# One layer of a hybrid decoder with 32 experts: an expert's tokens are gathered already transposed, by matmuls with the tokens as weights

## The chip, the cores and the metric

The kernel is written in Bass, with every wait and every instruction placed by hand, and runs on one core of a Trainium2 chip. The metric is the device time of one execution in microseconds, lower is better. TensorE (PE), VectorE (DVE), ScalarE (ACT), GpSimd (POOL) and SyncE (SP) each run their own list in order and meet at semaphores. SP issues nearly all DMAs here.

## The reference, cut to what matters

A layer gets 256 prompt tokens and 64 sample tokens (T = 320, three tiles of 128, 128 and 64 tokens) of width 1024, everything in fp32. It computes a sliding-window attention and a gated linear attention, merges them into h, and ends in a mixture of experts, where each token goes to 4 of 32 experts:

```python
def expert_mlp(x, w1, b1, w2, b2):
    u = x @ w1 + b1
    x_glu = jnp.minimum(u[..., ::2], SWIGLU_LIMIT)
    x_lin = jnp.clip(u[..., 1::2], -SWIGLU_LIMIT, SWIGLU_LIMIT)
    return (x_glu * jax.nn.sigmoid(SWIGLU_ALPHA * x_glu) * (x_lin + 1.0)) @ w2 + b2

def moe(h, w_router, b_router, w1, b1, w2, b2):
    ...
    logits = jnp.dot(x2, w_router, preferred_element_type=jnp.float32) + b_router.astype(jnp.float32)
    top_v, top_e = lax.top_k(logits, TOP_K)
    gate = jax.nn.softmax(top_v, axis=-1)
    ...
    yb = lax.map(expert_block, (xb, blk_e)).reshape(n_rows, D_MODEL)
    y = jax.ops.segment_sum(yb.astype(jnp.float32) * row_g[:, None], row_tok, num_segments=T + 1)[:T]
```

An expert's w1 is 1024 x 2048 and its w2 1024 x 1024, 12.6 MB together, so the 32 experts bring 403 MB from HBM.

## The kernel before, in words

The attention part fills the first 300 us and is not touched. Then come the experts, two at a time: 16 pairs, the first and the last written out, the 14 between them a loop (`body`, L960 on PE, L1248 on ACT, L1713 on DVE). Each expert has 64 slots for its tokens; a second set of passes for experts with more than 64 tokens stands behind an `If` and does not run with these inputs.

The tokens of a pair are fetched by matrix products. DVE builds `pick`, 320 tokens x 128 slots of zeros and ones (`pick_tokens`, L1655; the 128 slots are 64 of each expert). PE multiplies `pick` with the normalized tokens `hn`: per half of the width three matmuls of 512 columns, one for each token tile, add up in a PSUM bank (`gather`, L872). The weights of such a matmul are a tile of `pick`; the third tile has 64 tokens, so its weights fill 64 rows of the array and not 128. ACT copies each half to SBUF (`copy_xe`, L1246). PE transposes it in eight blocks of 128 x 128 (L881), and DVE scales the result by the norm's weights and writes `xeT` (`take_tokens`, L1677). `xeT` is what the experts' first product needs.

For an expert, `up` (L899) is 8 steps of 4 matmuls, 64 slots x 512 columns, against w1; `copy_u` (ACT, L1223) brings the result to SBUF; `turn` (L913) transposes it in eight blocks; `swiglu` (DVE, L1685 to L1701, with a sigmoid on ACT, L1229) makes `hT`; `down` (L928) multiplies by w2; `copy_y` (ACT, L1235) brings that to SBUF, and `combine` (L945) spreads the pair's rows back to the tokens, with weights from `gpickT`, which `turn_gates` (L938) transposes and `copy_gates` (L1241) copies. DVE adds it to `acc` (L1706). Within a pair PE does: up of the first expert, down of the previous pair's second, turn, a combine, up of the second expert, two combines, down of the first expert, turn of the second, turn_gates, gather of the next pair.

Weights are in a ring of twelve 1 MB slots, 8 for w1 and 4 for w2. SP's list for an expert is 8 loads of w1, each behind the `up` step that frees the slot (L358), then 4 loads of w2, each behind the `down` step that frees it (L361). Since SP works in order, a late `up` holds back the w2 loads behind it too.

Banks: `up` writes banks 0 and 1, `turn` 2 and 3, `combine` 4 and 5 (`XB` is 4) and 2, `down` 6. Bank 7 is used by the transposes of half 0 and by `turn_gates`.

A matmul of fp32 is two instructions in the trace: the 6 matmuls of `gather` are x12 there. A transpose is one.

## Time and profile before

| what | value |
|---|---|
| time, median of 3 runs | 1270.28 us (1268.95 to 1272.7) |
| the profiled execution | 1270.28 us, its span 1268.1 us |
| PE busy | 1208.4 us (95%) |
| PE weight loads | 524.9 us (41%) |
| DVE, ACT busy | 347.7 us (27%), 185.9 us (15%) |
| mean granted clock of PE | 0.993 |
| DMA | 439.37 MB, 346 GB/s over the span |
| chain that ended last, by engine | PE 70%, DMA 19%, SPq 7%, ACT 2%, DVE 2% |

The span runs from the first to the last instruction; 2.2 us of the execution's time lie outside it. Busy time is the share of the span in which an engine had work, so 95% for PE does not say that PE is the limit at every moment: matmuls overlap, and the ends are modelled. The chain goes from the last instruction back to whatever released each step; its DMA share is time in which PE waited for weights.

### The profile page before, as it was taken

Reading aid. Unit: us, or ns where it says so; the run is one execution under the profiler, and the core shown is the slowest. Engines: PE = TensorE matmul, PEld = TensorE weight load, DVE = VectorE, ACT = ScalarE, POOL = GpSimd, SP = SyncE. Lnnn points to the kernel's source line nnn. Section 1 sums busy time; section 2 is a strip of 40 time slices with the busy share of each in tenths; the row PEclk is TensorE's granted clock in tenths of the full one; section 3 lists DMA queues with packets and bytes.
Section 4 is the critical chain, followed back from the end, with each engine's and each line's share of the span. In section 5 each row is a group of like instructions: output and inputs, shape, how many; then the busy total and the mean of one; then the engine's idle time right before and its main releaser. Section 6 shows DMA issues by size and latency. Waiting matters only on the chain.

```text
span 1268.1 us, 14549 instructions
## 1 busy us (share of the span) xinstructions
PE 1208.4 (95%) x5349; PEld 524.9 (41%) x5349; DVE 347.7 (27%) x727; ACT 185.9 (15%) x330; POOL 24.5 (2%) x49
## 2 busy tenths in 40 slices
PE   5999999998999999999999999999999999999987
PEld 4776677644333333333333333233333333333332
DVE  2505423614222232313132222222222223131222
ACT  2115321002110111101111101011111101010111
POOL 4101000000000000000000000000000000000000
PEclk9999999998999999999999999999999999999999
DMA  9734143844799999999999999999999999999996
GB/s 254 240 108 128 34 133 119 325 166 157 301 367 419 418 418 418 417 417 417 417 417 417 417 418 418 418 418 418 418 418 418 418 418 418 418 417 417 417 417 249
DMA packets 101452, 439.37 MB, mean 346 GB/s; under 512 B 15822, under 2 KB 31536, under 8 KB 68608
## 3 DMA queue, kind: packets, MB, share of 16 engines
q1 hardware_dynamic: 99632, 434.88, 86.2%
q0 software_dynamic: 1776, 4.09, 1.1%
q8 instruction: 19, 0.31, 0.1%
q14 instruction: 9, 0.07, 0.0%
q10 hardware_dynamic: 16, 0.00, 0.0%
HBM read 436.26 MB, written 3.67 MB: 347 GB/s over the span
## 4 chain that ended last, share of the span: by engine, by line
PE 70%; DMA 19%; SPq 7%; ACT 2%; DVE 2%; issue 1%; DVEq 0%; ACTq 0%
PE ps L899 24%; DMA ring<-in_w 18%; PE ps L928 11%; PE ps L567 10%; PE ps L872 8%; SPq L361 7%; PE ps L769 3%; PE ps L945 3%; PE ps L796 2%; PE ps L913 2%; PE ps L545 1%; PE ps L881 1%; ACT gbT L1246 1%; PE ps L686 1%; PE ps L801 1%
## 5 line engine op out<-in xcount | busy, mean ns | idle before, releaser
L899 PE MATMUL ps<-ring,gbT 128*64 128x512 f32 x2016 | 448.5, 596 | 20.0 <-DMA ring<-in_w 16.5
L899 PEld LDWEIGHTS ps<-ring,gbT 128*64 128x64 f32 x2016 | 141.5, 137 | 314.1 <-issue 256.9
L928 PE MATMUL ps<-ring,xnT 128*64 128x512 f32 x1024 | 231.8, 598 | 4.7 <-DMA ring<-in_w 2.2
L928 PEld LDWEIGHTS ps<-ring,xnT 128*64 128x64 f32 x1024 | 73.0, 137 | 157.0 <-issue 128.7
L1685 DVE TENSOR_TENSOR xnT<-ps,b1T 128x512 f32<-128x512 f32 x32 | 22.1, 692 | 417.6 <-PE ps L913 417.6
L567 PE MATMUL ps<-xnT,ring 128*128 128x320 f32 x464 | 132.3, 441 | 0.5 <-DVE xnT L1321 0.5
L1706 DVE TENSOR_TENSOR acc<-acc,ps 128x1024 f32<-128x1024 f32 x34 | 41.4, 1219 | 244.1 <-PE ps L945 244.1
L1223 ACT COPY gbT<-ps 128x1024 f32<-128x1024 f32 x32 | 32.4, 1012 | 490.6 <-PE ps L899 490.6
L567 PEld LDWEIGHTS ps<-xnT,ring 128*128 128x128 f32 x464 | 87.7, 193 | 38.5 <-issue 3.5
L872 PE MATMUL ps<-region,cst 128*128 128x512 f32 (+1 forms) x192 | 97.6, 634 | 1.6 <-DVE cst L1655 1.6
L945 PE MATMUL ps<-xnT,cst 128*128 128x512 f32 (+1 forms) x192 | 79.0, 616 | 6.5 <-ACT xnT L1236 6.5
L872 PEld LDWEIGHTS ps<-region,cst 128*128 128x128 f32 (+1 forms) x192 | 31.6, 190 | 55.5 <-issue 54.5
L1235 ACT COPY xnT<-ps 64x512 f32<-64x512 f32 x32 | 18.5, 578 | 243.3 <-PE ps L928 243.3
L945 PEld LDWEIGHTS ps<-xnT,cst 128*128 128x128 f32 (+1 forms) x192 | 25.0, 171 | 50.6 <-issue 48.5
L913 PEld LDWEIGHTS ps<-cst,gbT 128*128 128x128 f32 x256 | 33.1, 209 | 28.3 <-issue 23.5
L913 PE MATMUL ps<-cst,gbT 128*128 128x128 f32 x256 | 39.2, 296 | 2.8 <-ACT gbT L1223 2.8
L1677 DVE TENSOR_TENSOR gbT<-ps,cols 128x512 f32<-128x512 f32 x32 | 22.1, 692 | 56.6 <-PE ps L881 55.8
L796 PE MATMUL ps<-ring,xnT 128*128 128x512 f32 x64 | 27.7, 593 | 1.2 <-issue 1.2
L1246 ACT COPY gbT<-ps 128x512 f32<-128x512 f32 x32 | 18.8, 586 | 67.3 <-PE ps L872 67.3
L1229 ACT ACTIVATE gaT<-xnT 128x512 f32<-128x512 f32 x32 | 20.2, 630 | 29.3 <-DVE xnT L1689 29.3
L1665 DVE TENSOR_SCALAR oT<-cst,place,gates 128x64 f32<-128x64 f32 (+1 forms) x96 | 22.7, 304 | 0.7
L1701 DVE TENSOR_TENSOR xnT<-gbT,gaT 128x512 f32<-128x512 f32 x32 | 22.1, 692 | 2.6
(261 smaller groups left out, 672.5 us busy)
## 6 DMA issues: line engine op xcount, KB each, us to landing
ring<-in_w SPq DMA_DIRECT2D x380, 1024.0 KB, 21.6
ring<-in_w_in SPq DMA_DIRECT2D x15, 1024.0 KB, 5.6
ring<-in_w_o SPq DMA_DIRECT2D x1, 4096.0 KB, 16.0
acc<-in_x_prompt SPq DMA_DIRECT2D x4, 512.0 KB, 9.9
ring<-in_w_in SPq DMA_DIRECT2D x8, 256.0 KB, 5.7
ring<-in_w_a SPq DMA_DIRECT2D x2, 1024.0 KB, 10.0
ring<-in_w_b SPq DMA_DIRECT2D x1, 2048.0 KB, 15.1
region_kv<-in_w SPq DMA_DIRECT2D x2, 1024.0 KB, 25.2
```

The lines of the kernel that those rows point to most:

```text
L361: sp.dma_start(ring[:, 8 + j, :].rearrange("p (f c) -> p f c", f=2), w2v[e, j]).then_inc(w2_in[j], 16)
L567: mm = pe.matmul(ps[:, bank, 0:T], unit(m)[:, k, c:c + P], xnT[:, k, :], start=(k == 0), stop=(k == KD - 1))
L769: mm = pe.matmul(ps[:, u % 3, 0:T], w_sb[:, k, P * m:P * m + P], operand[:, k, :], start=(k == 0), stop=(k == 3))
L796: mm = pe.matmul(ps[:, (XB, VB_)[t] + c, :], xnT[:, k, t0:t0 + r], wo_sb[:, k, 512 * c:512 * c + 512], start=(k == 0), stop=(k == KD - 1))
L872: mm = pe.matmul(ps[:, XB + half, :], pick[0:r, t, :], hn[0:r, t, 512 * half:512 * half + 512], start=(t == 0), stop=(t == 2))
L899: mm = pe.matmul(ps[o:o + 64, q // 2, :], xeT[:, k, SLOTS * which:SLOTS * (which + 1)], tile[:, 512 * q:512 * q + 512], start=(k == 0), st ...
L913: mm = pe.transpose(ps[:, 2 + gl, o:o + P], u_sb[:, q, 256 * r + gl:256 * r + gl + 255:2], ident)
L928: mm = pe.matmul(ps[64 * c:64 * c + 64, 6, :], hT[:, which, order_of(f), :], ring[:, slot, D * (f % 2) + 512 * c:D * (f % 2) + 512 * c + 512],
L945: mm = pe.matmul(out, lhsT, rhs[:, 512 * half:512 * half + 512], start=True, stop=True)
L1223: nc.scalar.copy(u_sb[:, :, :], ps[:, 0:2, :]).then_inc(u_copied, 1)
L1246: nc.scalar.copy(xe[:, 512 * half:512 * half + 512], ps[:, XB + half, :]).then_inc(xe_copied, 1)
L1706: dve.tensor_tensor(acc[:, t, :], acc[:, t, :], ps[:, bank:bank + 2, :].rearrange("p a b -> p (a b)"), ALU.add).then_inc(comb_added, 1)
```

## The change

`gather` swaps the two operands. The weights are now 128-column blocks of `hn` (a token tile x 128 columns of the width) and `pick` is what streams through, so the result has the width on the partitions and the slots along the columns: it is `xeT` before the scaling. The copy by ACT, the eight transposes and the buffer `xe` go. In place of 6 matmuls of 512 columns and 8 transposes of 128 there are 24 matmuls of 128 columns, 12 per half, each half in four groups of three (token tiles of 128, 128 and 64 rows).

Both halves use bank 7, except in the first pair (banks 7 and 6), so the second half waits until DVE has emptied the bank (`xe_ready`), and `turn_gates`, which uses bank 7 as well, waits for the second emptying. PE's order at the end of a pair is now down, gather, turn_gates, turn (before: down, turn, turn_gates, gather). Gather no longer waits for the additions of the combines. DVE does `take_tokens` ahead of the second expert's `swiglu` and not behind it.

```diff
-            def gather(p, added, gates_copied):
-                pe.wait_ge(pick_ready, p + 1)
-                if added is not None:
-                    pe.wait_ge(comb_added, added)
+            def gather(p, gates_copied, fresh=False):
                 for half in range(2):
-                    for t, (_, r) in enumerate(TILES):
-                        mm = pe.matmul(ps[:, XB + half, :], pick[0:r, t, :], hn[0:r, t, 512 * half:512 * half + 512],
-                                       start=(t == 0), stop=(t == 2))
+                    bank = 7 - half if fresh else 7
+                    if half == 0:
+                        pe.wait_ge(pick_ready, p + 1)
+                        if gates_copied is not None:
+                            pe.wait_ge(gpT_copied, gates_copied)
+                    elif not fresh:
+                        pe.wait_ge(xe_ready, 2 * p + 1)
+                    for k in range(4):
+                        for t, (_, r) in enumerate(TILES):
+                            c = P * (4 * half + k)
+                            mm = pe.matmul(ps[:, bank, P * k:P * k + P], hn[0:r, t, c:c + P], pick[0:r, t, :],
+                                           start=(t == 0), stop=(t == 2))
                     mm.then_inc(gather_done, 1)
-                for half in range(2):
-                    bank = XB if half else 7
-                    pe.wait_ge(xe_copied, 2 * p + half + 1)
-                    if half == 0 and gates_copied is not None:
-                        pe.wait_ge(gpT_copied, gates_copied)
-                    for k in range(4):
-                        mm = pe.transpose(ps[:, bank, P * k:P * k + P],
-                                          xe[:, P * (4 * half + k):P * (4 * half + k) + P], ident)
-                    mm.then_inc(xt_done, 1)
...
-            def turn_gates(p):
+            def turn_gates(p, last):
                 pe.wait_ge(gpick_ready, p + 1)
-                pe.wait_ge(xe_ready, 2 * p + 2)
+                pe.wait_ge(xe_ready, 2 * p + (2 if last else 4))
...
                 down(2 * p, 0, loads + 1, first=fresh)
+                gather(p + 1, None if fresh else p)
+                turn_gates(p, False)
                 pe.wait_ge(comb_added, 3 * p + 3)
                 turn(2 * p + 1)
-                turn_gates(p)
-                gather(p + 1, 3 * p + 3, p + 1)
...
-            def copy_xe(p):
-                for half in range(2):
-                    act.wait_ge(gather_done, 2 * p + half + 1)
-                    nc.scalar.copy(xe[:, 512 * half:512 * half + 512], ps[:, XB + half, :]).then_inc(xe_copied, 1)
...
                 for half in range(2):
-                    dve.wait_ge(xt_done, 2 * p + half + 1)
-                    bank = XB if half else 7
+                    dve.wait_ge(gather_done, 2 * p + half + 1)
+                    bank = 7 - half if fresh else 7
...
-                swiglu(2 * p + 1, 2 * i + 1, 1)
                 if not last:
                     take_tokens(p + 1)
+                swiglu(2 * p + 1, 2 * i + 1, 1)
```

The end of a pair in PE's list, inside the loop, before: `down`, `turn`, `turn_gates` (two blocks of 128 rows, one of 64), then the gather into rows L872 and the transposes L881. REGISTER_ALU and ISA are the sequencer's own.

```order
L928 MATMUL ps<-ring,xnT 64x512 x16
L990 REGISTER_ALU
L913 MATMUL ps<-cst,gbT 128x128 x8
L935 REGISTER_ALU
L938 MATMUL ps<-cst,oT 128x128 x2
L938 MATMUL ps<-cst,oT 128x64
L867 REGISTER_ALU
L872 MATMUL ps<-region,cst 128x512 x6
L877 ISA
L881 MATMUL ps<-cst,gbT 128x128 x4
L877 REGISTER_ALU
L881 MATMUL ps<-cst,gbT 128x128 x4
```

The same place after the change; L924 is `down`, L877 the gather, L934 `turn_gates`, L909 `turn`:

```order
L924 MATMUL ps<-ring,xnT 64x512 x16
L869 REGISTER_ALU
L877 MATMUL ps<-cst,region 128x128 x12
L873 ISA
L877 MATMUL ps<-cst,region 128x128 x12
L932 REGISTER_ALU
L934 MATMUL ps<-cst,oT 128x128 x2
L934 MATMUL ps<-cst,oT 128x64
L990 REGISTER_ALU
L909 MATMUL ps<-cst,gbT 128x128 x8
```

The gather moved ahead of both transposing steps, and the L881 rows are gone. On DVE the end of a pair before: the last steps of the second `swiglu`, then `take_tokens` (L1677).

```order
L1694 TENSOR_SCALAR gbT<-gbT 128x512
L1696 SCALAR_TENSOR_TENSOR gbT<-gbT,xnT 128x512
L1700 REGISTER_ALU
L1701 TENSOR_TENSOR xnT<-gbT,gaT 128x512
L1673 REGISTER_ALU
L1675 REGISTER_ALU
L1677 TENSOR_TENSOR gbT<-ps,cols 128x512
L1675 REGISTER_ALU
L1677 TENSOR_TENSOR gbT<-ps,cols 128x512
```

And after, with `take_tokens` at L1667 and `swiglu` from L1675:

```order
L1699 TENSOR_TENSOR acc<-acc,ps 64x512
L1700 TENSOR_TENSOR acc<-acc,ps 64x512
L1663 REGISTER_ALU
L1665 REGISTER_ALU
L1667 TENSOR_TENSOR gbT<-ps,cols 128x512
L1665 REGISTER_ALU
L1667 TENSOR_TENSOR gbT<-ps,cols 128x512
L1672 REGISTER_ALU
L1675 ISA
L1675 TENSOR_TENSOR xnT<-ps,b1T 128x512
```

`take_tokens` now stands directly behind the additions of the combines.

## Rows read from the trace of the kernel before

**Rows 1.** The page: the span in 40 slices, busy share of the DMA engines

```profile
DMA  9734143844799999999999999999999999999996
```

**Rows 2.** Busy time by stretch, two pairs; columns as in the first line

```profile
core 0: us, PE busy (x) PEld busy (x) DVE busy (x) ACT busy (x) POOL busy (x), PEclk, DMA share, GB/s
421.27:478.12 56.85, 56.38 (x243) 20.56 (x244) 14.47 (x31) 7.20 (x11) 0.00 (x0) 1.00 1.02 418
652.29:712.53 60.24, 57.71 (x244) 20.00 (x244) 14.48 (x31) 7.20 (x11) 0.00 (x0) 1.00 1.02 418
```

**Rows 3.** The chain that ended last: start us, us, what

```profile
364.40 13.95 PE ps L899 x64
...
421.27 13.95 PE ps L899 x64
...
678.54 23.05 DMA ring<-in_w
...
1183.43 1.94 PE ps L928 x8
...
1194.30 13.97 PE ps L899 x64
```

**Rows 4.** Timeline of PE, the end of a pair: start us, us, engine, line, what

```profile
405.27 7.04 PE L928 MATMUL ps<-ring,xnT 128*64 128x512 f32 x32
412.24 1.23 PE L913 MATMUL ps<-cst,gbT 128*128 128x128 f32 x8
...
413.82 6.00 PE L872 MATMUL ps<-region,cst 128*128 128x512 f32 x12
419.75 1.40 PE L881 MATMUL ps<-cst,gbT 128*128 128x128 f32 x8
```

**Rows 5.** Timeline of PE's weight loads in the same gather, its first half

```profile
413.81 0.30 PEld L872 LDWEIGHTS ps<-region,cst 128*128 128x128 f32 x2
414.35 0.19 PEld L872 LDWEIGHTS ps<-region,cst 128*128 128x128 f32 x1 [0.24 <-issue]
414.78 0.19 PEld L872 LDWEIGHTS ps<-region,cst 128*128 128x128 f32 x1 [0.24 <-issue]
415.73 0.29 PEld L872 LDWEIGHTS ps<-region,cst 64*128 64x128 f32 x2 [0.76 <-issue]
416.78 0.30 PEld L872 LDWEIGHTS ps<-region,cst 128*128 128x128 f32 x2 [0.76 <-issue]
```

**Rows 6.** Timeline of PE, fp32 matmuls of 128 columns

```profile
44.96 1.95 PE L537 MATMUL ps<-ring,xnT 128*128 128x128 f32 x16
```

**Rows 7.** Timeline of PE, one transpose, and matmuls with 64 rows of weights

```profile
160.88 0.27 PE L630 MATMUL ps<-cst,ring 128*128 128x128 f32 x1
...
161.19 1.16 PE L664 MATMUL ps<-ring 64*128 64x128 f32 x16
162.28 0.54 PE L567 MATMUL ps<-xnT,ring 128*128 128x320 f32 x1
```

**Rows 8.** Timeline of DVE at the pair's end of rows 4

```profile
420.44 1.44 DVE L1677 TENSOR_TENSOR gbT<-ps,cols 128x512 f32<-128x512 f32 x2 [3.16 <-PE ps L881]
```

**Rows 9.** Timeline of the same pair's end, DVE and ACT

```profile
416.59 0.69 DVE L1701 TENSOR_TENSOR xnT<-gbT,gaT 128x512 f32<-128x512 f32 x1
416.89 0.59 ACT L1246 COPY gbT<-ps 128x512 f32<-128x512 f32 x1 [1.46 <-PE ps L872]
```

**Rows 10.** Timeline of PE, the first pair

```profile
302.77 7.50 PE L872 MATMUL ps<-region,cst 128*128 128x512 f32 x12 [1.59 <-DVE cst L1655]
...
311.65 7.09 PE L899 MATMUL ps<-ring,gbT 128*64 128x512 f32 x32
...
346.58 8.78 PE L928 MATMUL ps<-ring,xnT 128*64 128x512 f32 x32
```

**Rows 11.** Busy time by stretch, in the first pair; columns as in rows 2

```profile
304.00:306.00 2.00, 2.00 (x3) 0.43 (x2) 0.00 (x0) 0.00 (x0) 0.00 (x0) 0.53 0.00 0
...
348.00:350.00 2.00, 2.00 (x8) 0.65 (x6) 0.19 (x1) 0.00 (x0) 0.00 (x0) 0.50 1.03 434
```

More of the change, by code:

```diff
@@ L223, in layer @@
         u_sb = moe[:, 1024:2048].rearrange("p (q c) -> p q c", q=2)
-        xe = moe[:, 1024:2048]
         moe2 = xnT[:, :, :].rearrange("p a b -> p (a b)")
@@ L285, in layer @@
         w1_used, w2_used = sem("w1_used"), sem("w2_used")
-        pick_ready, gpick_ready, gather_done, xe_copied, xt_done, xe_ready, gpT_done, gpT_copied = (sem(n) for n in (
-            "pick_ready", "gpick_ready", "gather_done", "xe_copied", "xt_done", "xe_ready", "gpT_done", "gpT_copied"))
+        pick_ready, gpick_ready, gather_done, xe_ready, gpT_done, gpT_copied = (sem(n) for n in (
+            "pick_ready", "gpick_ready", "gather_done", "xe_ready", "gpT_done", "gpT_copied"))
         u_copied, ut_done, glu_biased, glu_ready, lin_biased, lin_ready, sig_ready, prod_ready, h_act = (sem(n) for n in (
@@ L964, in body @@
                 if first:
-                    gather(p, None if main else 3 * p + 3, None if main else p)
+                    gather(p, None if main else p, fresh)
+                if first and not main:
+                    pe.wait_ge(comb_added, 3 * p + 3)
                 up(2 * p, 0, first=fresh)
@@ L1007, in last_body @@
                 combine(3 * p + 2, 2, 2)
-                turn_gates(p)
+                turn_gates(p, True)
                 pe.wait_ge(comb_added, 3 * p + 3)
@@ L1241, in copy_gates @@
                 nc.scalar.copy(gpickT, ps[:, 7, 0:T]).then_inc(gpT_copied, 1)
-            def copy_xe(p):
-                for half in range(2):
-                    act.wait_ge(gather_done, 2 * p + half + 1)
-                    nc.scalar.copy(xe[:, 512 * half:512 * half + 512], ps[:, XB + half, :]).then_inc(xe_copied, 1)
             def body(p, first=False, main=False):
-                if first:
-                    copy_xe(p)
                 copy_u(2 * p, first=first and main)
@@ L1261, in body @@
                 gate_sigmoid(2 * p + 1)
-                copy_xe(p + 1)
             def last_body(p):
```

## The prediction, on record before the changed kernel ran

> **What bounds the kernel now.** I read the page's slices first, then the chain of waits, the busy time by stretch, and last the timeline of one pair's end. The slices say that the DMA engines are at nine tenths or more from about 380 us to the last slice [rows 1]: the 403 MB of expert weights arrive at 418 GB/s. The stretches say how both engines share a pair. A pair early in the stage takes 56.85 us and PE is busy for 56.38 of it; a pair in the middle takes 60.24 us with PE busy for 57.71, at the same 418 GB/s [rows 2]. So PE alone needs 56.85 us for a pair and DMA needs 60.24 (25.2 MB / 418 GB/s). At first PE trails behind the loads and catches up 3.4 us with every pair; later it is held by the loads. The chain shows both: 364.40 and 421.27, two pairs' first `up` 56.87 us apart, run on PE; later each pair has a piece of 23 us of DMA in it, as from 678.54 to 701.59 [rows 3]. From 1183.43, the last such step, to the end no load is in the chain. Three numbers follow: PE has 3.4 us per pair to spare in the steady state; over the 14 pairs from 364.40 to 1194.30 (829.9 us, mean 59.28) it has 2.4 us per pair to spare; and whatever PE loses before 364.40 or after 1183.43 has no cover.
>
> **The change part by part: what is removed.** From the first matmul of the gather to the first `up` of the next pair PE needs 421.27 - 413.82 = 7.45 us, of which the gather takes 5.93 (413.82 to 419.75) and the transposes 1.40 [rows 3, 4]. That leaves 0.1 us of idle time. The two copies by ACT, 0.59 us each [rows 9], are hidden: the first runs under the matmuls of the second half, the second under the transposes of the first. So the round trip over ACT that the change takes away costs PE almost nothing today, and the gain is at most the 1.40 us of transposes.
>
> **What is added on PE.** 24 fp32 matmuls of 128 columns, 48 instructions. The nearest row is L537, with the same shape of weights and of moving data: 16 instructions in 1.95 us; without the last one's own 0.27 [rows 7] that is 1.68 for 15 steps, 0.11 us each [rows 6]; 48 x 0.11 = 5.3 us, against 5.93 for twelve of 512 columns. The two layouts stream the same number of columns, so nothing is won or lost there. But the third token tile fills 64 rows and the others 128, and PE pays for each turn from one to the other. In the gather before, loads follow each other by 0.43 us (414.35 to 414.78); six instructions would take 2.58, and the six of a half take 416.78 - 413.81 = 2.97, with 0.76 us of idle time in the loader on both sides of the 64-row pair [rows 5]. One visit to the 64-row shape thus costs 0.39 us. Before, a gather had two visits (one per half); after, it has eight (one per group of three). 8 x 0.39 = 3.1 us. PE's work in a gather becomes 5.3 + 3.1 = 8.4 to 8.5 us. No row shows such a visit with 128 columns inside a stream. The nearest, 16 matmuls of 64 rows that run two abreast, takes 162.28 - 161.19 = 1.09 for eight steps of 0.111, so 0.20 more, with the first turn not in it [rows 7]. I bound a visit by 0.20 and 0.44 and take 0.39, the row of the same matmul pair.
>
> **The waits added.** Bank 7 holds one half, so PE waits twice for DVE. From the last matmul's start it is 0.27 us to its end (L630, a 128-column one too [rows 7]), then DVE's 0.69 us (half of 1.44), and 0.14 us from there to PE: 0.03 before DVE starts, 0.1 after [rows 8]. That is 1.1 us, 1.0 more than plain succession, twice: 2.0 us. The last way back from 64 rows lies inside each of these waits, minus 0.2 in all. Queued behind the second wait are `turn_gates`, `turn` and the next `up`, everything that PE does, so the waits are on its path in full. DVE is free for them: its additions follow the combines that stand ahead of `down`, 7 us of matmuls before the gather, and `take_tokens` now stands ahead of `swiglu`.
>
> **What moves at no cost.** `turn` and `turn_gates` take 1.58 us together as before (412.24 to 413.82). The second expert's `swiglu` starts about 10 us later against the gather; it is done 5.0 us after `turn` begins (412.24 to 417.28 [rows 4, 9]) and is wanted only after the next `up`, 13.95 us; without that cover PE would wait up to 5 us. SP, POOL: no instruction moves, but every load of w1 behind an `up` is issued when PE gets there.
>
> **The sum for a pair.** 8.5 + 2.0 - 0.2 = 10.3 us in place of 7.45: +2.9. PE's pair goes from 56.85 to 59.7 us. That is still under the 60.24 of DMA, but PE trails when the stage starts and now makes up only 0.5 us a pair, 7 us over 14 pairs. By the mean above it needs to make up (60.24 - 59.28) x 14 = 13.4 us before a load can hold it again. So it never gets there, and PE, not DMA, sets the end: 14 x 59.72 = 836.1 in place of 829.9, +6.2. The gather of the second pair, ahead of 364.40, adds its 2.9 uncovered.
>
> The first gather differs: two banks, so no wait between halves, and a granted clock of 0.53 still in the stretch from 304 to 306, after PE had idled 1.59 us [rows 10, 11]; I read the half clock as lasting to 305.9, 3.1 us into the gather. Before, it takes 311.65 - 302.77 = 8.88 us. After, a group of three costs 6 x 0.111 + 0.39 = 1.06 at full clock and 2.1 at half; 3.1 us of half clock do 1.5 groups, the other 6.5 take 6.9, and `up` follows at once: 10.1 us, +1.2. After 1194.30 no gather is left, and nothing there changes.
>
> Sum: 6.2 + 2.9 + 1.2 = +10.3 us on the profiled execution's 1270.28 (span 1268.1 and 2.2 outside), which is also the median of the runs: **1280.6 us**. With a visit at 0.20 PE's pair is 58.2 us, the loads hide it but for three gathers, and it is about +2.5; with 0.44 the pair is 60.1 and it is about +17.
>
> **Rivals.**
> 1. *The loads still hide it.* If the extra per pair is 2.4 us or less (say the waits for DVE are 0.75 us each), PE catches up just before the end and only three gathers are paid: the first, the second, and the one between 1183.43 and 1194.30. 1.1 + 2.4 + 2.4 = +6: 1276. For: the balance is within 0.5 us per pair. Against: all three prices are read from like instructions.
> 2. *The clock falls.* The granted clock was at half until 305.9 and again from 348 to 350, where PE was busy all the time [rows 11]; the `down` there took 8.78 us and not 7.04 [rows 4, 10], 1.7 more. The new gather has two pauses of 1 us and a third of its matmuls at 64 rows. If the half clock lasts to the end of the first gather, that is 8 x 2.1 = 16.9 us in place of 8.88, +8, and about 1.6 more in the `up` behind it: 1280.6 + 8.4 = 1289. If the clock also falls once in a pair behind a gather, each time costs some 1.7 us: +24 over 14 pairs, up to 1304. The Trainium skill, "TensorE: Matmul & The Clock Gate", section "A second HAM failure mode: psum-queue depth-cycling", tells of such a case, in which short idles between groups of matmuls make the clock go back and forth. Against: in the pairs of before, with turns, copies and short stalls, the clock stays at 1.00 [rows 2].
> 3. *Not slower.* If the turn to 64 rows costs nothing with 128-column matmuls, because the 0.39 us belongs to the long ones of 512 columns, PE's gather is 5.3 + 2.0 = 7.3 us against 7.45. The pair stays at 56.8 and under the loads, and the first gather, 7.1 against 8.88, gives 1.8 us: 1268.5. It decides from about 0.1 us per visit down. For: no row shows the turn inside a stream of short ones. Against: 0.20 with 128 columns [rows 7]. The Trainium skill, "TensorEngine Tiling (Array Packing)", section "Key Properties", says that a change of tiling mode drains the engine; taken for short matmuls as for long ones, that rules this rival out.
>
> **How the numbers follow.** 0.50 for the forecast (own range 1273 to 1287), 0.14 for rival 1, 0.26 for rival 2, 0.10 for rival 3 and smaller costs of that kind. The range from 1273 to 1297 holds the forecast, most of rival 1, and of rival 2 the cold first gather and a fall in a quarter of the pairs; a fall in every pair and rival 3 are left out, some 0.2. A difference of 0.3% is 3.8 us, about what this kernel's measurement can tell. Rival 3's time lies within it: same 0.08, faster 0.03, slower 0.89.
>
> **What would show it.** Right: the `up` starts of two neighbouring pairs 59.7 us apart in all of the stage; PE's waits for `ring` gone from the chain, its DMA share near nothing; in the gather's loads, a 64-row pair after every four, with idle time on both sides, a half 4.1 to 4.3 us from first to last matmul; two pauses of 1 us. The DMA share stays at nine tenths or more. Wrong: pairs at 60.2 with DMA in the chain (rival 1), a granted clock of 0.5 past the first gather or in the loop (rival 2), halves of 2.7 us (rival 3).

## The result and the profile after

| what | before | after |
|---|---|---|
| time, median of 4 runs | 1271.5 us (1269.0 to 1273.1) | 1335.8 us (1317.6 to 1338.6) |
| span of the profiled execution | 1268.1 us | 1323.5 us |
| mean granted clock of PE | 0.993 | 0.952 |
| PE busy | 1208.4 us (95%) | 1264.3 us (96%) |
| ACT busy | 185.9 us | 167.2 us |

The ratio is 1.048 with a 95% interval of 1.040 to 1.055: slower, by some 64 us and not by the 10 us of the forecast, and outside the range of 1273 to 1297. The profiled execution of after is one of its milder ones; the other executions had spans from 1315.4 to 1337.0 and mean clocks from 0.960 down to 0.941. All sums below are made on the two profiled spans, 55.4 us apart.

From the page of after, the shares of the chain that ended last, the granted clock and the busy share of the DMA engines in the 40 slices:

```profile
PE 93%; DVE 3%; ACT 1%; issue 1%; DMA 1%; SPq 0%; ACTq 0%; DVEq 0%
...
PEclk9999999996999899999999898979999998999899
DMA  9733046833789999999999999989999999899992
```

Two things changed. The chain has hardly any DMA left, 1% in place of 19%, so PE is the limit, as forecast. And the clock, at full in the expert stage of before but for the start of the first gather, one short fall and the last 3 us, has dents up to the end; where it is deepest (the 7) the DMA engines have an 8 in place of the 9 of [rows 1].

Busy time by stretch of after (us, then busy time of PE, PEld, DVE, ACT and POOL with counts, granted clock, DMA share, GB/s): the first gather, the 14 pairs of the loop, and three single periods, each from the `up` of one pair's second expert to that of the next:

```profile
301.98:316.94 14.96, 14.96 (x48) 11.37 (x49) 0.69 (x1) 0.00 (x0) 0.00 (x0) 0.50 0.00 1
373.29:1248.96 875.67, 849.90 (x3796) 358.68 (x3795) 202.47 (x420) 84.43 (x126) 0.00 (x0) 0.94 0.98 402
645.10:704.82 59.72, 57.88 (x272) 24.09 (x271) 14.46 (x31) 6.03 (x9) 0.00 (x0) 1.00 1.02 417
704.82:768.56 63.74, 61.90 (x272) 26.53 (x272) 14.46 (x31) 6.03 (x9) 0.00 (x0) 0.92 0.98 399
832.41:897.68 65.27, 63.43 (x272) 27.36 (x272) 14.47 (x31) 6.03 (x9) 0.00 (x0) 0.90 0.94 385
```

The third row is the forecast's period at full clock, 59.72 us against 59.7 predicted. The other two hold the same 272 matmul instructions and take 4.0 and 5.6 us more at a mean clock of 0.92 and 0.90. Of the 875.67 us of the loop, 98 are at half clock (1.2 GHz in place of 2.4), in eleven stretches of 3.4, 10.2 or 13.7 us.

The timeline of PE in after within the period at full clock (start us, us, engine, line, what; L924 is `down`, L877 the gather, L934 `turn_gates`, L909 `turn`, L895 `up`):

```profile
661.81 7.04 PE L924 MATMUL ps<-ring,xnT 128*64 128x512 f32 x32
668.78 4.30 PE L877 MATMUL ps<-cst,region 128*128 128x128 f32 x24
673.86 4.30 PE L877 MATMUL ps<-cst,region 128*128 128x128 f32 x24 [0.78 <-DVE gbT L1667]
678.94 0.64 PE L934 MATMUL ps<-cst,oT 128*128 128x128 f32 x3 [0.78 <-DVE gbT L1667]
679.51 1.23 PE L909 MATMUL ps<-cst,gbT 128*128 128x128 f32 x8
680.66 1.51 PE L895 MATMUL ps<-ring,gbT 128*64 128x512 f32 x6
```

From the gather's start to `up` it is 11.9 us, the 10.3 of the sum and 1.6 of `turn` and `turn_gates`. The same place four pairs earlier, in the same kernel:

```profile
421.14 4.30 PE L877 MATMUL ps<-cst,region 128*128 128x128 f32 x24
426.22 6.48 PE L877 MATMUL ps<-cst,region 128*128 128x128 f32 x24 [0.78 <-DVE gbT L1667]
433.48 0.99 PE L934 MATMUL ps<-cst,oT 128*128 128x128 f32 x3 [0.79 <-DVE gbT L1667]
434.40 1.98 PE L909 MATMUL ps<-cst,gbT 128*128 128x128 f32 x8
```

Here the clock column falls to half at 427.6, 1.4 us into the second half. The rest of that half, the gates and the turn run at half rate (turn 1.98 in place of 1.23), the second pause of the chain falls into it, and the clock is back only at 437.8, 1.5 us into the next `up`. The chain of waits shows the worst form, in the period of 65.27 us (start us, us, what):

```profile
856.16 4.24 PE ps L877 x24
...
860.42 0.70 DVE gbT L1667
...
861.17 7.58 PE ps L877 x24
...
868.77 0.70 DVE gbT L1667
...
869.52 0.98 PE ps L934 x3
870.50 1.92 PE ps L909 x8
872.42 15.06 PE ps L895 x64
```

The whole second half is at half clock (7.58 in place of 4.24), and the `up` of 13.9 us takes 15.06.

Where the 55.4 us come from:

| stretch | before | after | difference | forecast |
|---|---|---|---|---|
| start of the first gather | 302.77 | 301.98 | -0.8 | 0 |
| first gather | 8.88 | 14.96 | +6.1 | +1.2 |
| its `up` to the second expert's | 18.13 | 20.52 | +2.4 | 0 |
| second expert's `up` to pair 2 | 34.62 | 35.83 | +1.2 | +2.9 |
| 14 pairs | 829.90 | 875.67 | +45.8 | +6.2 |
| the rest | 73.8 | 74.6 | +0.8 | 0 |

The fourth line is the forecast's 2.9 less the 1.7 us of the fall that before has at 348 [rows 11] and after has not. "The rest" is what follows the loop; the half clock that begins at 1240.0 lasts 1.2 us into it. Of the 45.8 us of the loop, 14 x 59.72 = 836.1 account for 6.2, to the tenth what was forecast. The other 39.6 come with the half clock. Its eight stretches of 10.2 and 13.7 us all begin in the second half of a gather or just as it starts, with visits to the 64-row shape still ahead. The three of 3.4 us begin in `turn`, behind all visits, as here at 495.9:

```profile
489.96 4.30 PE L877 MATMUL ps<-cst,region 128*128 128x128 f32 x24 [0.78 <-DVE gbT L1667]
495.62 1.89 PE L909 MATMUL ps<-cst,gbT 128*128 128x128 f32 x8
```

### The profile page after: what moved, and what is told of

Read it like the earlier page. It is cut to its first block, busy times and chain, and to the rows that moved or that the text cites. A ratio compares the mean times of both kernels' runs of the same rounds, so it can differ in the third digit from the quotient of the medians.

```text
span 1323.5 us, 15341 instructions
## 1 busy us (share of the span) xinstructions
PE 1264.3 (96%) x5797; PEld 612.5 (46%) x5797; DVE 347.4 (26%) x727; ACT 167.2 (13%) x298; POOL 24.4 (2%) x49
## 4 chain that ended last, share of the span: by engine, by line
PE 93%; DVE 3%; ACT 1%; issue 1%; DMA 1%; SPq 0%; ACTq 0%; DVEq 0%
PE ps L895 35%; PE ps L924 17%; PE ps L877 12%; PE ps L566 9%; PE ps L941 6%; PE ps L768 3%; PE ps L909 2%; PE ps L795 2%; DVE gbT L1667 2%; PE ps L544 1%; PE ps L934 1%; ACT xnT L1234 1%; PE ps L685 1%; PE ps L800 1%; DMA acc<-in_x_sample 1%
## 5 line engine op out<-in xcount | busy, mean ns | idle before, releaser
L895 PE MATMUL ps<-ring,gbT 128*64 128x512 f32 x2016 | 453.2, 608 | 1.0 <-DVE acc L1700 1.0
L895 PEld LDWEIGHTS ps<-ring,gbT 128*64 128x64 f32 x2016 | 144.4, 141 | 297.5 <-issue 295.8
L924 PE MATMUL ps<-ring,xnT 128*64 128x512 f32 x1024 | 225.3, 592 | 1.3 <-issue 1.3
L877 PE MATMUL ps<-cst,region 128*128 128x128 f32 (+1 forms) x768 | 162.5, 348 | 13.4 <-DVE gbT L1667 11.8
L877 PEld LDWEIGHTS ps<-cst,region 128*128 128x128 f32 (+1 forms) x768 | 122.8, 219 | 61.4 <-issue 26.3
L924 PEld LDWEIGHTS ps<-ring,xnT 128*64 128x64 f32 x1024 | 73.1, 137 | 147.3 <-issue 147.0
L1675 DVE TENSOR_TENSOR xnT<-ps,b1T 128x512 f32<-128x512 f32 x32 | 22.1, 691 | 313.3 <-PE ps L909 313.3
L1667 DVE TENSOR_TENSOR gbT<-ps,cols 128x512 f32<-128x512 f32 x32 | 22.1, 691 | 243.0 <-PE ps L877 243.0
L909 PE MATMUL ps<-cst,gbT 128*128 128x128 f32 x256 | 46.9, 337 | 2.9 <-ACT gbT L1221 2.9
L909 PEld LDWEIGHTS ps<-cst,gbT 128*128 128x128 f32 x256 | 38.5, 213 | 17.5 <-issue 11.4
L1239 ACT COPY cst<-ps 128x320 f32<-128x320 f32 x16 | 6.8, 427 | 169.0 <-PE ps L934 169.0
L934 PE MATMUL ps<-cst,oT 128*128 128x128 f32 (+1 forms) x48 | 13.0, 355 | 11.8 <-DVE gbT L1667 11.8
```

The lines of the kernel that those rows point to most:

```text
L877: mm = pe.matmul(ps[:, bank, P * k:P * k + P], hn[0:r, t, c:c + P], pick[0:r, t, :], start=(t == 0), stop=(t == 2))
L895: mm = pe.matmul(ps[o:o + 64, q // 2, :], xeT[:, k, SLOTS * which:SLOTS * (which + 1)], tile[:, 512 * q:512 * q + 512], start=(k == 0), st ...
L909: mm = pe.transpose(ps[:, 2 + gl, o:o + P], u_sb[:, q, 256 * r + gl:256 * r + gl + 255:2], ident)
L924: mm = pe.matmul(ps[64 * c:64 * c + 64, 6, :], hT[:, which, order_of(f), :], ring[:, slot, D * (f % 2) + 512 * c:D * (f % 2) + 512 * c + 512],
L934: mm = pe.transpose(ps[:, 7, t0:t0 + r], gpick[0:r, t, :], ident[0:r, 0:r])
L1667: dve.tensor_tensor(xeT[:, 4 * half:4 * half + 4, :], ps[:, bank, :].rearrange("p (k s) -> p k s", k=4), wide(cols[:, 8 + 4 * half:12 + 4 ...
```

## Experiments

Each was timed beside the kernel before, which stood at 1274.7, 1273.0 and 1272.2 us in the three groups below; after itself was not run again beside them. A ratio is the kernel's time over that of before; falls, pairs and gathers are those of one profiled execution each. "Pair" is the time from a pair's first `up` to the next pair's where PE is the limit; in after it lies between 60.9 and 65.7 us. A fall is a stretch at half clock, a visit is a turn of the array to the 64-row shape and back. What a text of an expectation calls a theory is explained there.

### Visits and waits, one without the other

**t_outer**: after, with the token tile as the outer loop, so that a half visits the 64-row shape once and not four times. Both waits stay.

```diff
-                    for k in range(4):
-                        for t, (_, r) in enumerate(TILES):
+                    for t, (_, r) in enumerate(TILES):
+                        for k in range(4):
...
-                                           start=(t == 0), stop=(t == 2))
+                                           start=(t == k == 0), stop=(t == 2), skip_group_check=True)
```

> The changed kernel with its 48 matmul instructions of a gather in another order: token tile outside, column block inside, so that the 64-row tile is visited once per half and not four times. The two waits for VectorE stay. Theory A (the turns to 64 rows, which leave the array idle, are what brings the granted clock down): a gather at full clock takes 5.3 + 2 x 0.39 + 2.0 us, PE's pair 57.4 us, under the loads' 60.2; the granted clock stays at 1.00 in the loop, and the time is 1266 to 1274 us. Rival B (the two pauses of 1 us for VectorE bring it down): the clock still falls in most gathers, 1280 us or more.

**pad**: after, with the third tile filled up with rows of zeros, so that no matmul of the gather has 64 rows; DVE builds the third tile of `pick` over 128 rows too. Both waits stay.

```diff
+            pool.memset(hn[64:128, 2, :], 0.0).then_inc(pads_ready, 1)
...
-                            mm = pe.matmul(ps[:, bank, P * k:P * k + P], hn[0:r, t, c:c + P], pick[0:r, t, :],
+                            mm = pe.matmul(ps[:, bank, P * k:P * k + P], hn[:, t, c:c + P], pick[:, t, :],
...
```

> The changed kernel with the third token tile filled up to 128 rows by zeros, so that no matmul of the gather has 64 rows: same 48 instructions, no turn of shape inside the gather. Theory A: PE's pair is 56.5 us, the loads set the pace, granted clock 1.00 in the loop, 1264 to 1272 us. Rival B (pauses): clock falls as in the changed kernel, over 1280. Rival C (matmuls of 128 columns are enough by themselves, since each waits for its weights): also over 1280.

**two_banks**: after, with the second half in a bank of its own, so that no wait for DVE stands between the halves or behind them (DVE reads the same bank). The eight visits stay.

```diff
-                    bank = 7 - half if fresh else 7
+                    bank = (7, 6 if fresh else XB)[half]
...
-                        pe.wait_ge(xe_ready, 2 * p + 1)
+                        pe.wait_ge(comb_added, 3 * p)
...
-                pe.wait_ge(xe_ready, 2 * p + (2 if last else 4))
+                pe.wait_ge(xe_ready, 2 * p + (2 if last else 3))
```

> The changed kernel with its second half in another bank (4), so that neither the second half nor the transposes of the gates wait for VectorE; the eight turns to 64 rows stay. Theory A: the clock still falls in gathers; PE's pair at full clock is 57.7 us, with the falls about 60 to 62; 1280 to 1310 us. Rival B (pauses): clock stays at 1.00, 1266 to 1274.

**pieces**: the kernel before, with each of its 512-column matmuls cut in four and put in groups of three. Its gather has eight visits, its copies and transposes stay.

```diff
-                    for t, (_, r) in enumerate(TILES):
-                        mm = pe.matmul(ps[:, XB + half, :], pick[0:r, t, :], hn[0:r, t, 512 * half:512 * half + 512],
-                                       start=(t == 0), stop=(t == 2))
+                    for k in range(4):
+                        for t, (_, r) in enumerate(TILES):
+                            c = P * (4 * half + k)
+                            mm = pe.matmul(ps[:, XB + half, P * k:P * k + P], pick[0:r, t, :], hn[0:r, t, c:c + P],
+                                           start=(t == 0), stop=(t == 2))
```

> The kernel before, with each of its 512-column gather matmuls cut into four of 128 columns, in groups of three token tiles: pick is still the weights, the copies by ScalarE, the transposes and the order stay, but there are 48 instructions and eight turns to 64 rows per gather. Theory A: the gather takes 8.4 us in place of 5.9, PE's pair 59.4 us at full clock, and the clock falls in gathers as in the changed kernel: 1290 to 1330 us. Rival B (pauses for VectorE, of which there are none here): clock stays, about 1275 us.

Measured:

| kernel | time, us | ratio (95%) | pair, us | falls in the loop | gather to `up`, first pair, us |
|---|---|---|---|---|---|
| t_outer | 1272.3 | 0.9995 (0.997 to 1.002) | 57.40 | none | 10.56 |
| pad | 1270.4 | 0.997 (0.995 to 0.998) | 57.02 | none | 8.16 |
| two_banks | 1280.2 | 1.005 (1.003 to 1.007) | 58.01 | none | 14.96 |
| pieces | 1286.7 | 1.011 (1.007 to 1.014) | 59.37 | none | 16.85 |

Busy time in the 14 pairs of the loop of two_banks:

```profile
374.92:1206.15 831.23, 815.88 (x3796) 334.31 (x3795) 202.56 (x420) 84.40 (x126) 0.00 (x0) 1.00 1.01 416
```

and of pad:

```profile
366.92:1198.54 831.62, 785.72 (x3796) 317.50 (x3795) 202.58 (x420) 84.45 (x126) 0.00 (x0) 1.00 1.01 416
```

Either change alone takes all the falls out of the loop, whose clock column is at 1.00. With the pair under the 60.24 us of the loads, PE catches up again and the loop takes 1.3 and 1.7 us more than before. The spans of the two executions, 1280.2 and 1272.3 us, differ ahead of the loop, which in two_banks starts 8.0 us later (374.92 against 366.92) after a first gather 6.8 us longer. That is also why two_banks, with no falls in the loop, lies above the 1266 to 1274 us of its rival B. The prices of the forecast hold: t_outer has six visits fewer, 59.72 - 57.40 = 2.3 = 6 x 0.39, and pieces costs 59.37 - 56.85 = 2.5, the same six visits and a little more, with 128-column matmuls. Only pad's pair was put too low, 57.02 for 56.5: eight visits fewer save 59.72 - 57.02 = 2.7 us where the waits stay. Neither the visits (two_banks, pieces) nor waits of 0.78 us (t_outer, pad) bring the clock down on their own. The falls that pieces was expected to have did not come; its time is still above the 1275 us of the other theory, since its first gather, with the transposes behind it, ran 16.85 us (8.88 in before), nearly all of it at half clock.

### Which of the two pauses, and both cures at once

**gap_first**: after, with the second expert's `turn` ahead of `turn_gates`. The pause between the halves stays, the one behind the second half is covered.

```diff
                 gather(p + 1, None if fresh else p)
-                turn_gates(p, False)
                 pe.wait_ge(comb_added, 3 * p + 3)
                 turn(2 * p + 1)
+                turn_gates(p, False)
```

> The changed kernel with turn set ahead of the transposes of the gates: the pause between the halves stays, the second wait for VectorE is covered by eight transposes; eight turns to 64 rows stay. The runs so far leave this: neither the turns alone (two_banks, pieces) nor the pauses alone (t_outer, pad) bring the clock down in the loop. Theory D (it is the sum of idle time of the array in one stretch): with one pause of two the falls become rare or go, PE's pair is 58.8 us at full clock, 1278 to 1295 us. Rival E (a pause in the midst of a gather with the turns is enough): falls in most gathers as before, over 1310 us.

**gap_second**: after, with that `turn` between the halves. The first pause is covered, the one ahead of `turn_gates` stays.

```diff
-            def gather(p, gates_copied, fresh=False):
+            def gather(p, gates_copied, fresh=False, between=None):
...
+                        if between:
+                            between()
...
-                gather(p + 1, None if fresh else p)
+                def turn_between():
+                    pe.wait_ge(comb_added, 3 * p + 3)
+                    turn(2 * p + 1)
+                gather(p + 1, None if fresh else p, between=turn_between)
                 turn_gates(p, False)
-                pe.wait_ge(comb_added, 3 * p + 3)
-                turn(2 * p + 1)
```

> The changed kernel with turn between the halves of the gather, so that eight transposes cover the first wait; the wait after the second half, ahead of the transposes of the gates, stays. Theory D: as gap_first, 1278 to 1295 us. Rival E: the pause between the halves was the cause, so the clock stays at 1.00 in the loop and the time is 1278 to 1284. If transposes count for the clock as an idle array does, both this and gap_first stay over 1310.

**pad_banks** and **outer_banks**: pad and two_banks together, and t_outer and two_banks together. Both have neither the waits nor the eight visits; the edits are those shown, as here in pad_banks.

```diff
-                    bank = 7 - half if fresh else 7
+                    bank = (7, 6 if fresh else XB)[half]
...
-                            mm = pe.matmul(ps[:, bank, P * k:P * k + P], hn[0:r, t, c:c + P], pick[0:r, t, :],
+                            mm = pe.matmul(ps[:, bank, P * k:P * k + P], hn[:, t, c:c + P], pick[:, t, :],
```

> The changed kernel without either suspect: third tile filled up to 128 rows by zeros, and two banks, so no pause. PE's pair 55.0 us, loads set the pace at 60.2 from early on; clock 1.00 in the loop. What is left against the kernel before is the start (two gathers) and the last pair: each gather 6.9 us or less in place of 7.45. 1264 to 1272 us, faster than pad by 1 to 3 us.

> The changed kernel with one visit to the 64-row shape per half (token tile outside) and two banks. PE's pair 55.6 us; clock 1.00 in the loop; 1264 to 1273 us, within 1.5 us of pad_banks.

Measured:

| kernel | time, us | ratio (95%) | pair, us | clock in the loop |
|---|---|---|---|---|
| gap_first | 1324.1 (1300.7 to 1335.7) | none, the times lie too far apart | 58.9 to 64.8 | 0.92 |
| gap_second | 1286.4 | 1.009 (1.006 to 1.013) | 58.75 | 0.99 |
| pad_banks | 1266.7 | 0.996 (0.993 to 0.998) | 54.96 | 1.00 |
| outer_banks | 1269.1 | 0.997 (0.994 to 1.000) | 55.69 | 1.00 |

Busy time of gap_first from the end of the first pair over most of its loop, then of gap_second in all of it:

```profile
372.00:1221.00 849.00, 834.99 (x3654) 358.83 (x3654) 197.08 (x414) 82.21 (x123) 0.00 (x0) 0.92 0.97 396
```

```profile
376.00:1210.22 834.22, 816.51 (x3796) 339.65 (x3795) 201.14 (x420) 83.40 (x126) 0.00 (x0) 0.99 1.01 415
```

Each has one pause of about 1 us and eight visits, yet gap_first falls in nearly every pair, mostly for 10.2 or 13.7 us, and gap_second four times for 3.4 us. (The profiled execution of gap_first, span 1333.5, is the slowest of its four, so its 0.92 does not say that it falls deeper than after. Its fastest, 1300.7 us, is still 13 above the slowest of gap_second, 1287.3.) So gap_first came out above the range of theory D, most of its executions over the 1310 of rival E, and gap_second in the range of D. It is not the sum of idle time in a pair that decides; where the pause stands does. That transposes are for the clock like an idle array is ruled out too, since gap_second did not stay over 1310. The timeline of PE in gap_first behind the pause between the halves:

```profile
432.03 7.55 PE L877 MATMUL ps<-cst,region 128*128 128x128 f32 x24 [0.78 <-DVE gbT L1667]
439.51 1.98 PE L909 MATMUL ps<-cst,gbT 128*128 128x128 f32 x8
```

The half behind the pause takes 7.55 us, with its four visits and practically all at half clock. In gap_second eight transposes stand in that place:

```profile
547.28 1.23 PE L911 MATMUL ps<-cst,gbT 128*128 128x128 f32 x8
548.35 4.20 PE L879 MATMUL ps<-cst,region 128*128 128x128 f32 x24
553.33 0.64 PE L936 MATMUL ps<-cst,oT 128*128 128x128 f32 x3 [0.79 <-DVE gbT L1670]
```

All 13 falls of gap_first behind the first gather's begin in the second half, with visits ahead, and last 6.8 to 13.7 us; the four of gap_second begin in `turn_gates` or the `up` behind it (this one at 554.0), with no visit ahead, and last 3.4. That agrees with the split seen in after and goes for the length of a fall. Why a dense stretch between the halves makes falls rarer is argued from two kernels and not shown further.

pad_banks and outer_banks came out in their ranges, with pairs as expected. pad_banks lies 3.7 us under pad and not 1 to 3, and the two 2.4 us apart and not 1.5; the executions of one kernel spread by 12 us.

### Filling the pauses, and pauses without visits

**filled**: after, with one 512-column matmul ahead of each of the two waits. Its product goes to a free bank and is not used.

```diff
+            def busy(n):
+                for _ in range(n):
+                    pe.matmul(ps[:, XB, :], ident, cst[:, 0:512], start=True, stop=True)
...
+                        pe.wait_ge(comb_added, 3 * p)
+                        busy(1)
                         pe.wait_ge(xe_ready, 2 * p + 1)
...
                 gather(p + 1, None if fresh else p)
+                busy(1)
                 turn_gates(p, False)
```

> The changed kernel with one extra 512-column fp32 matmul (0.86 us at full clock, its result is used by nobody) ahead of each of the two waits for VectorE, so that the array works in the pauses; the waits, the eight turns and the order are as in the changed kernel, and PE's pair at full clock stays about 59.9 us. Theory E (falls need an idle array between or behind the halves of a gather that turns to 64 rows eight times): the clock stays at 1.00 in the loop, and the time is what the sum of the prediction gives with a cold first gather, 1280 to 1288 us. Rival F (the low rate of the whole stretch from down to up, turns and transposes, is the cause, or the length of the stretch): falls go on, over 1305 us.

**pad_slow**: pad, with DVE emptying each half three times, twice of them into spare space. No visits, but both pauses longer.

```diff
+                    if not fresh:
+                        for spare in (region_r[:, 2048:2560], kbT[:, :, :].rearrange("p a b -> p (a b)")[:, 0:512]):
+                            dve.tensor_tensor(spare.rearrange("p (k s) -> p k s", k=4), ps[:, bank, :].rearrange("p (k s) -> p k s", k=4),
+                                              wide(cols[:, 8 + 4 * half:12 + 4 * half].unsqueeze(2), [P, 4, P]), ALU.mult)
```

> The kernel pad (third tile filled up to 128 rows, no turns in the gather) with VectorE emptying each half three times over (two of them into spare space), so each pause is about 2.3 us and not 1: 4.7 us of idle per gather, about what two pauses and eight turns make in the changed kernel (2.0 + 3.1). PE's pair 59.8 us at full clock. If idle time in sum is what counts (theory D): the clock falls in the loop, over 1295 us. If the turns to 64 rows have a part of their own: it stays at 1.00 and the time is 1280 to 1287 us.

**warm_after** and **warm_pad**: after, and pad_banks, with five such 512-column matmuls in the routing just ahead of the first gather, whose products are not used (`busy` as in filled).

```diff
+            busy(1)
...
+            busy(2)
...
+            busy(2)
```

> The changed kernel with five extra 512-column fp32 matmuls (results unused) in the routing ahead of the first gather: one behind the last turn of h, two behind the logits, two behind the counts. They are to have the clock up when the first gather starts. Theory: the first gather takes 8.6 us and not 15.0, the first up 14.0 to 16 and the time falls by 4 to 8 us against the changed kernel, the falls in the loop stay. Rival: the clock is down at that place anyway, and the time is the same or longer by the 1 to 3 us that the extra matmuls delay the routing.

> The same five extra matmuls in the kernel pad_banks, the fastest so far. If the clock is up in its first gather and in the first up in every execution, the spread of its times (1262 to 1274) closes to the lower end, 1260 to 1265; if not, 1266 to 1272.

Measured:

| kernel | time, us | ratio (95%) | pair, us | clock in the loop | first gather, us |
|---|---|---|---|---|---|
| filled | 1287.4 | 1.012 (1.008 to 1.016) | 59.77 | 1.00 | 14.96 |
| pad_slow | 1302.7 | 1.024 (1.020 to 1.027) | 60.5 to 63.5 | 0.96 | 8.08 |
| warm_after | 1321.1 (1307.9 to 1323.5) | 1.036 (1.030 to 1.041) | 60.9 to 65.7 | 0.94 | 8.35 |
| warm_pad | 1264.3 (1263.7 to 1265.4) | 0.993 (0.991 to 0.996) | 54.96 | 1.00 | 5.46 |

The timeline of PE in filled, at the end of the second pair (L883 is the gather, L867 the matmul put in, L940 `turn_gates`):

```profile
428.23 4.30 PE L883 MATMUL ps<-cst,region 128*128 128x128 f32 x24
432.45 1.13 PE L867 MATMUL ps<-cst 128*128 128x512 f32 x2
433.42 4.19 PE L883 MATMUL ps<-cst,region 128*128 128x128 f32 x24
437.54 1.13 PE L867 MATMUL ps<-cst 128*128 128x512 f32 x2
438.50 0.58 PE L940 MATMUL ps<-cst,oT 128*128 128x128 f32 x3
```

and the 14 pairs of its loop:

```profile
380.40:1217.22 836.82, 833.02 (x3851) 346.67 (x3850) 202.59 (x420) 84.42 (x126) 0.00 (x0) 1.00 1.01 416
```

Theory E is borne out, and this comes closest to the kernel that the forecast described. Its halves follow each other by 5.2 us against 5.1 in after, so it is no shorter in any of its parts; only the array is not idle in the pauses. The clock stays at 1.00, each of the 14 pairs takes 59.77 to 59.79 us, and the loop 836.8 against the 836.1 predicted. It takes 38.9 us off the loop of after by adding work to it. Its time of 1287.4 us is the 1280.6 of the forecast and the half clock of the first pair, which costs 4.9 us more in the gather and 2.2 in the `up` behind it; small differences cancel. (The profiled execution took 1293.4: its first gather starts at 309.24, 6.5 us later than in before, after two stretches at half clock in the attention part.)

pad_slow, in all of its loop and in a stretch of 4 us behind one of the longer pauses between the halves:

```profile
365.45:1225.90 860.45, 801.20 (x3796) 335.51 (x3795) 234.86 (x476) 84.38 (x126) 0.00 (x0) 0.96 1.00 407
```

```profile
420.00:424.00 4.00, 4.00 (x22) 4.00 (x23) 0.00 (x0) 0.00 (x0) 0.00 (x0) 0.57 1.00 402
```

Its PE waits 1.98 us for DVE behind each half, where pad waited 0.78, and with that alone the clock falls, 18 times in the loop, and the kernel is slower than before by 2.4% (2.0 to 2.7). So visits are not needed for a fall if the pauses are long enough. The time is over the 1295 us of theory D, but the sum of idle time alone, which theory D goes by, had failed between gap_first and gap_second. But here every fall in the loop lasts 3.4 us, also the four that begin with the second half, while in after, where the gather at half clock is still cut by visits, most last 10.2 or 13.7. That the visits keep the clock down once it has fallen is what these kernels suggest.

The last two settle the first gather. In warm_after it runs at full clock and takes 8.35 us in place of 14.96 (the forecast's PE work of 8.5), but the loop keeps its falls, at a clock of 0.94. So a cold start is not what brings them on. Its loop starts 8.4 us earlier than that of after (364.86 against 373.29), what was expected; the medians lie 14.7 us apart, more than the expected 4 to 8, and its own executions 15.6, so the rest is not explained. In warm_pad:

```profile
301.94:307.40 5.46, 5.46 (x50) 5.34 (x49) 0.69 (x1) 0.00 (x0) 0.00 (x0) 1.00 0.01 3
358.17:1186.49 828.32, 785.51 (x3795) 313.91 (x3794) 202.61 (x420) 84.40 (x126) 0.00 (x0) 1.00 1.01 416
```

The gather takes 5.46 us, the forecast's 5.3 for 48 instructions without visits, against 8.88 in before. Pair 2 starts 364.40 - 358.17 = 6.2 us earlier, the loop is 1.6 us shorter, and 1.2 are lost again at the end. Together these are the 6.6 by which its span of 1261.5 is shorter than 1268.1. It is the fastest kernel here, 0.7% under before; pad and pad_banks are 0.3 and 0.4% under it, also clear of their intervals. That is little for a PE that needs 1.9 us less in every pair: the loads set the rest. Whether before with the same five matmuls would gain as much was not tried.

## Why the prediction was wrong, step by step

The step that failed is the granted clock: the sum put it at 1.00 in the whole loop and so at no cost, and it cost 39.6 us. The first gather's term was too small as well. The other steps held.

- **What bounds.** Right. PE replaced the loads as the limit for the whole stage, the DMA share of the chain went from 19% to 1%, and no pair is held at 60.24 by a load.
- **PE's work in the gather.** Right. Halves of 4.30 us on the timeline, 0.39 us per visit in t_outer, 5.46 us for the whole gather with neither visits nor waits (warm_pad). Rival 3 (a turn that costs nothing with short matmuls) falls: 128-column matmuls pay it as the long ones do. The Trainium skill, "TensorEngine Tiling (Array Packing)", section "Key Properties", says that a change of mode drains the engine; two_banks agrees, at 0.38 us a visit: with eight visits its pair is 58.01, and 54.96 in pad_banks with none.
- **The two waits.** Right in size: 0.78 us twice, with 0.3 for the last matmul's end, and both in the chain. Without them a pair is 59.72 - 58.01 = 1.7 us shorter (two_banks); 2.0 - 0.2 was the sum's.
- **What moves at no cost.** Right. The later `swiglu` is not in the chain, and t_outer, with the same order, has pairs of 57.40 where 57.4 was expected.
- **The loads hide nothing more (rival 1).** Right, but only as long as the balance is as close as read: at 58.0 or less PE catches up (two_banks), at 59.4 it does so at the very end (pieces: 12 pairs of 59.37, then 59.99 and 60.21).
- **The clock in the loop.** This step failed, and with it the forecast. The sum took every pair at full clock, on the ground that before holds 1.00 through turns, copies and short stalls [rows 2]. That was evidence for its own pauses only: before stands idle for about 0.1 us there. Rival 2 named the mechanism and had 0.26. Its price was too low as well: one fall per pair at 1.7 us, from the fall of before at 348, which stands in a dense `down`. In the gather, with its visits and pauses, most falls last 10 us and more. Rival 2 also gave 1304 as the most, where its two cases together, 8.4 and 24 us, come to 1313. Measured in the loop: 98 us at half clock, 39.6 us of time, 2.8 per pair.
- **The first gather.** The term was too small: +1.2 forecast, +6.1 measured, and 2.4 more in the `up` behind it. The half clock did not end at 305.9 as in before, but at 321.8, after the gather was over. Rival 2 had this as a case too, with 16.9 us; it was 14.96, so a group of three with its visit takes 1.87 us at half clock and not 2.1.
- **The sum.** Forecast 10.3. Measured 55.4 in the profiled execution: the 10.3, 4.8 more ahead of the loop, 39.6 for the clock in the loop and 0.8 behind it, 0.1 apart by rounding.

The cause of the 39.6 is shown by undoing: filling the two pauses (filled), taking them away (two_banks) or taking away six of the eight visits (t_outer) or all of them (pad) each ends all falls in the loop. The other executions of these four say the same, with mean clocks of 0.983 to 0.996 against 0.941 to 0.960 in after. After was not run again beside them; warm_after beside filled, and gap_first beside gap_second, show that the falls were still there in the later two groups, while the first group (t_outer, pad, two_banks, pieces) has no such neighbour. The prediction would have had reason to rate rival 2 higher if it had compared the idle time of the array from the gather to the next `up`: about 0.9 us in before, visits included, and 1.6 in waits and 3.1 in visits in after. The comparison alone would not have decided it, since two_banks and pieces have the 3.1 us in visits and no fall. The Trainium skill, "TensorE: Matmul & The Clock Gate", section "A second HAM failure mode: psum-queue depth-cycling", tells of short idles between groups of matmuls that make the clock go back and forth; after and filled agree, with eleven stretches in the loop and none.

What stays open: why falls are so much more frequent with a pause between the halves than with one behind them (13 in gap_first, 4 in gap_second), and why some pairs of after have none (65.27 us beside 59.72 in one execution). How long a fall lasts goes with the visits ahead of it, in after, warm_after, gap_first and gap_second alike.

## What to carry to other kernels

Where a change puts PE's hand-offs to another engine into a stretch of short or partly filled matmuls, price the clock and not only the wait: here the two waits of a pair cost 1.7 us as waiting and 2.8 us as clock. Give the hand-off a second PSUM bank, put other matmuls into it, or fill up the small tile with zeros; each of these alone brought 1335.8 us back to between 1270 and 1288. And a row that shows the clock at 1.00 is evidence for the pauses that it contains, not for longer ones.

## What the runs showed of the hardware

- The first gather, with eight changes between 128 and 64 rows, was busy by the PE column in all of its 14.96 us and did not leave the half clock in which it started (after, two_banks, filled). The same gather started and stayed at full clock, 8.35 us, when five 512-column matmuls stood in the routing ahead of it (warm_after). Without the changes (pad) it started at half clock and took 8.16 us at a mean of 0.66, so it came out of it.
- A fall that began with such changes ahead lasted 6.8 to 13.7 us (after, gap_first); one that began behind them lasted 3.4 us (after, gap_second).
- More work made the kernel faster: two unused matmuls per pair took 38.9 us off the loop.
- Two pauses of 0.78 us did nothing to the clock in a gather without visits (pad), two of 1.98 us brought it down 18 times in 14 pairs (pad_slow).
- A slower PE also slows the loads: at 65.27 us per pair they fell from 417 to 385 GB/s, because each load of w1 waits for the `up` step that frees its slot.
